# Layer 1's output projections one unit later, and a reordered end of the last job

### What does this kernel compute?

```python
# the mixer of layer 1
...
    qkv = x @ w_qkv + b_qkv
    q, k, v = jnp.split(qkv, [Hq * hd, (Hq + Hkv) * hd], axis=-1)
    q = q.astype(f32).reshape(B, nb, BLK, Hkv, G, hd)
    k = k.astype(f32).reshape(B, nb, BLK, Hkv, hd)
    v = v.astype(f32).reshape(B, nb, BLK, Hkv, hd)
    pad = ((0, 0), (1, 0), (0, 0), (0, 0), (0, 0))
    k_band = jnp.concatenate([jnp.pad(k, pad)[:, :-1], k], axis=2)   # (B,nb,2*BLK,Hkv,hd)
    v_band = jnp.concatenate([jnp.pad(v, pad)[:, :-1], v], axis=2)
    scores = jnp.einsum('bnqhgd,bnjhd->bnhgqj', q, k_band) * (hd ** -0.5)   # (B,nb,Hkv,G,BLK,2BLK)
    qi = jnp.arange(BLK)[:, None]
    jj = jnp.arange(2 * BLK)[None, :]
    rel = jj - BLK - qi                                   # key_pos - query_pos
    valid = (rel <= 0) & (rel > -SWA_WINDOW)
    scores = jnp.where(valid, scores, -jnp.inf)
    sink = sinks.astype(f32).reshape(Hkv, G)[None, None, :, :, None, None]
    m = jnp.maximum(jnp.max(scores, axis=-1, keepdims=True), sink)
    pr = jnp.exp(scores - m)
    denom = jnp.sum(pr, axis=-1, keepdims=True) + jnp.exp(sink - m)
    out = jnp.einsum('bnhgqj,bnjhd->bnqhgd', pr / denom, v_band)
    out = out.reshape(B, S, Hq * hd).astype(x.dtype)
    return out @ w_out + b_out


def sqrelu_mlp(x, w_up, w_down):
    h = jax.nn.relu(x @ w_up)
    return (h * h) @ w_down


def sqrelu_mlp(x, w_up, w_down):
...
    h = x
    for i in range(DEPTH):
        j = i // N_MIXERS
        if i % N_MIXERS == 0:
            mix = gla_mixer(h, gla_w_in[j], gla_w_gk_up[j], gla_b_gk[j], gla_norm_g[j], gla_w_out[j])
        else:
            mix = swa_mixer(h, swa_w_qkv[j], swa_b_qkv[j], swa_sinks[j], swa_w_out[j], swa_b_out[j])
        h = layer_norm(DEEPNORM_ALPHA * h + mix, ln1_g[i], ln1_b[i])
        h = layer_norm(DEEPNORM_ALPHA * h + sqrelu_mlp(h, mlp_w_up[i], mlp_w_down[i]), ln2_g[i], ln2_b[i])
        gate = jax.nn.sigmoid(h @ ple_w_gate[i] + ple_b_gate[i])
        h = h + gate * (p[i] @ ple_w_proj[i])
    return h
```

### What does the change do?

- In layer 1's mixer, wo of row tile t is listed from unit 2t+4 on and no longer from unit 2t+3 on, with a gap of 0 where it was 0.2. The gaps of q1, k1 and v1 are a little smaller, that of the scores of unit 3 is larger, and the projections that are left over after the last unit are three and no longer two.
- The input p of the last job is loaded at the start of that job's main part, into blocks 0 and 1 of the other chain's arena (`ar[0]`), once the down steps of job 14 are done. Before, its load was the last of the steps held back.
- So the held steps are now gb, gt, gb, gt, gb, gt, gb, gb of job 14 (eight steps, none of them a load).
- In the last job the transposes, gt and gb take turns over all eight PSUM banks and no longer over four.
- The last job's row passes are moved: the first to right behind the normalisation of row 0, the second ahead of all the held steps, the third and fourth behind the four transposes. Before, two stood ahead of the held steps and two in the middle of them.

```diff
--- before.py
+++ after.py
@@ -168,7 +168,7 @@
         if hand and i > 3 and i % 2 == 0:
             out.append((("hp", j, i // 2 - 2), 0.2))
     out.append((("gb", j, NT - 1, 1), 1.0))
-    if j + 1 < NJ:
+    if j + 2 < NJ:
         out.append((("lp", j + 1), 0))
     if hand:
         out += [(("hc", j, NT - 1), 0), (("hp", j, NT - 2), 0.3), (("hp", j, NT - 1), 2.0)]
@@ -232,28 +232,29 @@
 def pre1_steps(j):
 
     out = [(("lh", j), 0)]
-    out += [(("q1", j, cc), 0.9) for cc in range(8)]
-    out += [(("k1", j, m), 0.9) for m in range(2)]
-    out += [(("v1", j, t), 0.7) for t in range(NT)]
+    out += [(("q1", j, cc), 0.8) for cc in range(8)]
+    out += [(("k1", j, m), 0.8) for m in range(2)]
+    out += [(("v1", j, t), 0.5) for t in range(NT)]
     out += [(("bo", j, t), 0) for t in range(NT)]
     out.append((("lw", j), 0))
     nu = 2 * NT
     for u in range(nu + 1):
-        if u > 2:
-            t, half = (u - 3) // 2, (u - 3) % 2
-            out.append((("wo", j, t, half), 0.2))
+        if u > 3:
+            t, half = (u - 4) // 2, (u - 4) % 2
+            out.append((("wo", j, t, half), 0))
             if half:
                 out.append((("rst", j, 1, t), 0))
             elif t:
                 out.append((("nrm", j, 1, t - 1), 0))
         if u < nu:
-            out.append((("sc", j, u, 0), 1.0 if u > 2 else 1.8))
+            out.append((("sc", j, u, 0), 1.0 if u > 3 else 1.8))
         if u:
             out += [(("va", j, u - 1), 1.0), (("vb", j, u - 1), 0), (("vc", j, u - 1), 0)]
         if u < nu:
             out.append((("sc", j, u, 1), 1.0))
     out.append((("kv", j), 0))
-    out += [(("wo", j, NT - 1, 0), 1.5), (("nrm", j, 1, NT - 2), 0), (("res", j, 1, 0), 0), (("wo", j, NT - 1, 1), 0.7)]
+    out += [(("wo", j, NT - 2, 1), 1.0), (("rst", j, 1, NT - 2), 0)]
+    out += [(("wo", j, NT - 1, 0), 1.0), (("nrm", j, 1, NT - 2), 0), (("res", j, 1, 0), 0), (("wo", j, NT - 1, 1), 0.7)]
     out += [(("rst", j, 1, NT - 1), 0), (("nrm", j, 1, NT - 1), 0)]
     out += [(("tr", j, 1, q), 0.5 if q else 3.0) for q in range(4)]
     return out + [(("res", j, 1, t), 0) for t in range(1, NT)]
@@ -320,7 +321,7 @@
         if j + 1 < NJ:
             side += pre_steps(j + 1)
         else:
-            side = side[1:]
+            side[0] = (("lp", j), 0)
             side, held = side[:-8], side[-8:]
         main = up_steps(j, 4 * SHARED_UP if j == 1 else 0, 32) + down_steps(j)
         if 2 <= j < 7:
@@ -334,7 +335,9 @@
     rows = [("res", NJ - 1, 2, t) for t in range(NT)]
     held = [s for s, _ in held]
     at = last.index(("tr", NJ - 1, 2, 0))
-    return out + last[:at] + rows[:2] + held[:4] + rows[2:] + held[4:] + last[at:]
+    out.insert(out.index(("nrm", NJ - 1, 2, 0)) + 1, rows[0])
+    last[at + 4:at + 4] = rows[2:]
+    return out + last[:at] + [rows[1]] + held + last[at:]
 
 
 def unit_of(step):
@@ -558,6 +561,10 @@
         def xin(c, kc):
             return blk(c, A_X + kc)
 
+        def p_in(j):
+
+            return pT[:].rearrange("p k t -> p (k t)") if j < NJ - 1 else blk(0, 0, 2)
+
         def gate(c, t):
             return blk(c, A_G + 2 * t, 2)
 
@@ -591,6 +598,9 @@
             k = step[0]
             if k in ("gkl", "da", "v", "q", "k", "ra") and step[1] == 1:
                 side[step] = turn % 4
+                turn += 1
+            elif k in ("tr", "gt", "gb") and step[1] == NJ - 1 and (k != "tr" or step[2] == 2):
+                side[step] = turn % 8
                 turn += 1
             elif k in ("tr", "hp", "gt", "gb", "gkl", "da", "v", "q", "k", "ra", "q1", "k1", "v1"):
                 side[step] = 4 + turn % 4
@@ -727,7 +737,7 @@
                         if due("pT", 16 * N("lp", j)):
                             pe.wait_ge(S["pT"], 16 * N("lp", j))
                         for k2 in range(2):
-                            ins = pe.matmul(ps[b][:], lhsT=pT[:, k2, tile_of(t)], rhs=wpj[:, half_of(half * 2 + k2)], start=(k2 == 0), stop=(k2 == 1))
+                            ins = pe.matmul(ps[b][:], lhsT=p_in(j)[:, k2 * 512 + t * 128:k2 * 512 + t * 128 + 128], rhs=wpj[:, half_of(half * 2 + k2)], start=(k2 == 0), stop=(k2 == 1))
                         ins.then_inc(S["pe_pj"], 1)
                         empty[b] = ("dve_pj", N(*step))
                     elif kind == "hp":
@@ -1519,12 +1529,15 @@
                     elif kind == "lp":
                         _, j = step
                         layer = layer_of(j)
-                        if j:
+                        if j == NJ - 1:
+                            if due("pe_dn", N("dn", j - 1, 1, 3, NT - 1)):
+                                pool.wait_ge(S["pe_dn"], N("dn", j - 1, 1, 3, NT - 1))
+                        elif j:
                             if due("pe_pj", N("gb", j - 1, NT - 1, 1)):
                                 pool.wait_ge(S["pe_pj"], N("gb", j - 1, NT - 1, 1))
                             if due("dve_gt", N("gt", j - 1, NT - 1, 1)):
                                 pool.wait_ge(S["dve_gt"], N("gt", j - 1, NT - 1, 1))
-                        pool.dma_start(out=pT[:].rearrange("p k t -> p (k t)"), in_=pt_d[layer, group_of(j)]).then_inc(S["pT"], 16)
+                        pool.dma_start(out=p_in(j), in_=pt_d[layer, group_of(j)]).then_inc(S["pT"], 16)
                         if j in (0, NG):
                             pool.dma_start(out=wpj[:], in_=wpj_d[layer]).then_inc(S["wpj"], 16)
                             pool.dma_start(out=bgb[:], in_=bgr_d[:, layer * D:(layer + 1) * D]).then_inc(S["bgb"], 16)
```

### Where does the old version spend its time?

One profiled execution on the slowest core, in us unless ns is written; L12 is line 12 of the kernel. 1 busy time (PEld: TensorE's weight loads), 2 busy tenths in 40 slices (PEclk: granted clock), 3 DMA queues, 4 the chain that ended last, 5 costly groups with the idle time before them and its releaser, 6 DMA issues.

```text
span 3231.1 us, 47749 instructions; the slowest of 8 cores (3206.9 to 3231.1 us)
## 1 busy us (share of the span) xinstructions
PE 3098.8 (96%) x15968; PEld 1434.3 (44%) x15968; DVE 1501.6 (46%) x2395; ACT 1556.2 (48%) x2803; POOL 851.7 (26%) x519
## 2 busy tenths in 40 slices
PE   6889999999999999999999999999999999999997
PEld 2444444444444444444444444344444434444443
DVE  3640445445354553545545354553535455453515
ACT  4663345546455464554545445454544535454442
POOL 1330213124131241412305124050412405051222
PEclk9988999999999999999999999999999999999998
DMA  9859876869878798785744836264463626446342
GB/s 289 194 130 188 238 221 153 222 170 239 221 175 219 173 235 228 175 220 167 225 154 144 241 131 220 104 221 152 157 218 137 227 104 221 149 154 215 128 157 82
DMA packets 91342, 597.62 MB, mean 185 GB/s; under 512 B 10496, under 2 KB 11008, under 8 KB 31232
## 3 DMA queue, kind: packets, MB, share of 16 engines
q1 hardware_dynamic: 77184, 498.41, 46.8%
q0 software_dynamic: 13920, 96.15, 17.1%
HBM read 583.18 MB, written 93.85 MB: 210 GB/s over the span
## 4 chain that ended last, share of the span: by engine, by line
PE 81%; DVE 6%; ACT 5%; issue 4%; DMA 2%; POOL 1%; DVEq 0%; ACTq 0%; SPq 0%; POOLq 0%
PE ps L669 25%; PE ps L686 22%; PE ps L895 6%; PE ps L716 6%; PE ps L908 3%; PE ps L781 3%; PE ps L791 3%; PE ps L801 3%; PE ps L701 2%; PE ps L730 1%; DMA lnr_sb<-bor 1%; PE ps L928 1%; PE ps L950 1%; PE ps L918 1%; PE ps L968 1%
## 5 line engine op out<-in xcount | busy, mean ns | idle before, releaser
L669 PE MATMUL ps<-xT,ring 128*128 128x512 bf16 x4096 | 961.1, 384 | 0.7 <-ACT xT L1308 0.4
L686 PE MATMUL ps<-ring,ar 128*128 128x512 bf16 x4096 | 953.3, 382 | 0.1
L669 PEld LDWEIGHTS ps<-xT,ring 128*128 128x128 bf16 x4096 | 399.2, 99 | 469.9 <-issue 56.8
L686 PEld LDWEIGHTS ps<-ring,ar 128*128 128x128 bf16 x4096 | 388.1, 98 | 472.0 <-issue 67.7
L1552 POOL TENSOR_TENSOR h<-h,lnr_sb 128x1024 f32<-128x1024 f32 x128 | 318.1, 2485 | 658.1 <-ACT h L1321 618.3
L1272 ACT ACTIVATE tmpa<-ps 128x512 f32<-128x512 f32 x512 | 302.3, 591 | 375.0 <-PE ps L669 374.7
L1555 POOL TENSOR_TENSOR h<-h,lnr_sb 128x1024 f32<-128x1024 f32 x128 | 315.2, 2463 | 18.9 <-POOL h L1552 0.9
L895 PE MATMUL ps<-ring,xT 128*128 128x512 bf16 x1024 | 240.0, 382 | 42.8 <-DVE xT L1244 36.6
L1003 DVE TENSOR_TENSOR ar<-tmpa,ps 128x512 bf16<-128x512 f32 x128 | 87.9, 686 | 403.5 <-ACT tmpa L1272 403.5
L1276 ACT ACTIVATE ar<-tmpa 128x512 bf16<-128x512 f32 x384 | 241.8, 630 | 37.2 <-ACT tmpa L1272 2.6
L716 PE MATMUL ps<-ring,xT 128*128 128x512 bf16 x1024 | 245.4, 384 | 3.2 <-DVE xT L1043 3.0
(11 more groups left out here) (137 smaller groups left out, 3404.2 us busy)
## 6 DMA issues: line engine op xcount, KB each, us to landing
ring<-wsb SPq DMA_DIRECT2D x354, 1024.0 KB, 7.5
lnr_sb<-lnr POOLq DMA_DIRECT2D x32, 1024.0 KB, 8.6
wsb<-ring SPq DMA_DIRECT2D x26, 1024.0 KB, 14.1
wsb<-ws POOLq DMA_DIRECT2D x23, 1024.0 KB, 15.2
ring<-ws POOLq DMA_DIRECT2D x20, 1024.0 KB, 13.2
h<-x SPq DMA_DIRECT2D x32, 512.0 KB, 16.5
hmid<-h SPq DMA_DIRECT2D x32, 512.0 KB, 8.3
h<-hmid SPq DMA_DIRECT2D x32, 512.0 KB, 12.0
```

Of the source, the lines that this page charges most:

```text
L669: ins = pe.matmul(ps[b][:], lhsT=wt[:, ((m % 4) * 8 + kc) * 128:((m % 4) * 8 + kc + 1) * 128], rhs=xT[c][:, kc, :], start=(kc == 0), stop= ...
L686: ins = pe.matmul(ps[b][:], lhsT=blk(c, kk)[:, tile_of(t)], rhs=wt[:, half_of(kc)], start=(kk == 0), stop=(kk == 31))
```

### How fast was the old version?

| what | value |
|---|---|
| time, median of 3 executions | 3216.89 us (3216.33 to 3218.57) |
| the profiled execution, its own time | 3232.7 us |
| span of its slowest core (core 3), which the rows show | 3231.1 us |
| spans of all its cores | 3206.9 to 3231.1 us |
| TensorE matmul busy | 3098.8 us (96% of the span) |
| VectorE, ScalarE, GpSimd busy | 46%, 48%, 26% |
| TensorE on the chain of work that ended last | 81% |
| granted TensorE clock, core 3 / cores of the other die | 0.985 / 0.992 to 0.993 |
| MLP up steps (L669) and down steps (L686), TensorE busy | 961.1 and 953.3 us |
| layer 1's part from 1700 to 3100 us, TensorE busy | 1356.8 us of 1400 |

### What did the forecast say?

The prediction took TensorE to bound the kernel, so that idle time before its matmuls counts. Its terms, 33 + 7 + 5 = 45 us, took 3217 us to 3172 us, with a range of 3163 to 3187 us.

### Did it help?

Faster: a run takes 1.4% less time than it did.

The changed kernel takes 3170.5 us (median of 4, 3169.9 to 3172.9) where the kernel before takes 3217.7 us (median of 4, 3216.3 to 3219.1): a ratio of 0.9855, with a 95% interval of 0.9838 to 0.9872, or 47.2 us less (41.2 to 52.1 by the interval). The spans of the two profiles differ by 62.8 us, which is more than the gain, since the profile of before shows a core whose granted clock was 0.985 where others had 0.993; comparisons of times here leave disturbed runs out.

A forecast was written before the change was run, and what follows sets the result against it.

The forecast's parts named there:

- TensorE bounds the kernel, so its idle time in front of the projections is on the path.: Layer 1: TensorE is busy 1356.8 of 1400 us, so the idle time in front of its matmuls is what counts.
- 36.6 us of waits removed, 4 given back, minus 33.: Layer 1's output projection: its 36.6 us of waits for the division go, 4 us return as small new waits: minus 33.
- The load of p, minus 7.: End of the last job: TensorE's 7.24 us wait for p goes when p is loaded at the job's start: minus 7.
- Eight banks and moved row passes let the gate projections begin 4 to 7 us earlier, minus 5.: Last job: transposes lose 3.4 us of bank waits, evictions reach ScalarE sooner, gate projections begin 4 to 7 us earlier: minus 5.
- "bank waits": Last job's transposes: 3.4 us of TensorE waiting for PSUM banks, which eight banks were to remove.
- about 1 us for the first row pass: Last job: the first row pass ahead of a normalisation costs about 1 us of the gate projections' earlier begin.
- the last step: End of the last job: eight banks and moved row passes start the gate projections 4 to 7 us earlier, minus 5.
- The way to a slower kernel: Waits return before values or scores, the row pass delays the last transposes, later projections each job's: about 3225 us, chance 0.02.

### Why was the prediction right in its sum, and wrong in one step?

The main cause of the 47.2 us is the later place of layer 1's output projections. With the new list of layer 1's mixer alone the kernel took 3180.1 us against 3217.6 us, 37.5 us less; the delay of one unit with the old gaps already took 29.5 us, and TensorE's waits at the projection fell from 36.6 to 6.1 us.

- *TensorE bounds the kernel, so its idle time in front of the projections is on the path.* Right. With the delay alone the idle time at the projections fell by 30.5 us and that at the scores rose by 3.6 us, and the kernel became 29.5 us faster.
- *36.6 us of waits removed, 4 given back, minus 33.* The mechanism was right, and two wrong sizes cancelled. More came back than 4 us: 6.1 us at the projection and 2.2 us more at the scores. The projection still writes the bank from which VectorE reads the denominators. The prediction took one unit of the trace, where that reading was early enough; once per job VectorE is busy with LayerNorms and reads them late. Against that stands an effect of the new gaps which the sum left out: the same delay with the old gaps took 3188.1 us, 8.0 us more, of which 5.1 us are waits of the transposes for the normalised rows. The prediction named the denser weave only as a source of new waits. By the waits, 30.5 + 5.1 - 2.2 = 33.4 us went away. The 37.5 us measured have an interval of 32.5 to 43.1 us, so they do not show the term to be too small.
- *The load of p, minus 7.* Right. With the early load alone the kernel took 3212.2 us against 3220.8 us, 8.6 us less (interval 4.8 to 12.6), and the stretch behind the last down steps fell from 52.6 to 44.1 us: the wait of 7.2 us, and the slower matmuls behind it.
- *Eight banks and moved row passes let the gate projections begin 4 to 7 us earlier, minus 5.* This step failed. In the changed kernel they begin 1.2 us later behind the down steps than before (19.7 against 18.5 us). With the row passes put back in their old places the end is 1.1 us shorter (44.2 against 45.3 us) at the same total time, 3170.5 us; with four banks instead of eight TensorE waits for the same things, 2.5, 2.2 and 2.0 us. Two things were overlooked. First, the "bank waits" of the transposes were waits for the gates of the held steps (gate steps of the job before, held back to stand ahead of the transposes). With eight banks and the row passes in their old places the transposes waited 3.0 us where the kernel before had 4.8, but the held steps 2.0 us where it had 0.2, and the gate projections began no earlier (18.8 us). More banks do not make the gates faster: ahead of the longest of these waits VectorE itself stood idle for 2.33 us, for ScalarE. Second, the prediction gave about 1 us for the first row pass ahead of the other rows' normalisation. It cost 2.3 us on VectorE: the normalisation of the last row began 1.0 us later, behind ScalarE's part of the pass, and took 2.04 us where it takes 0.80 us with GpSimd idle.

So the last step brought about -1 us for the 5 forecast. The three measured steps, 37.5 + 8.6 - 1.1, make 45 us, and the rest up to 47.2 us is within their intervals. The first two were above their forecasts of 33 and 7 by 6 us in the medians, and not clear of them. That the sum of 45 us came so close is thus partly luck: a step that failed by 6 us, and a give-back that was twice as large as forecast, were made good by gaps that the sum did not count and by what lies within the noise.

The way to a slower kernel, that the projection's wait comes back in front of the scores or values, was real but small: the scores' wait for the exponential went from 0.8 to 3.0 us, and a wait of 2.2 us for a bank that stood at the projection before stands at the values now.

### What carries over to other kernels?

When a static order makes TensorE wait about 1 us at the same consumer in every unit, list the consumer one unit later, and look at what else it shares with the producer (here a PSUM bank), for that sets what remains. Look at the slack around the moved step as well: here the gaps between the steps were worth 8 us. A wait for a bank is a wait for the work that empties it, and the engine that empties it may wait for a third one; here more banks only let TensorE reach its next wait sooner. When a small load stands last in an engine's queue behind long work, give it a dead buffer and issue it early: here that alone gave all that was gained at the end of the last job.

### What did the runs show of the hardware that was not expected?

A VectorE instruction that reads two operands from SBUF, or the one that writes the normalised rows, takes far longer while GpSimd runs a row pass. In the changed kernel, `h<-fbuf,h` takes 2.05 us from 3129.80 on, during the pass that began at 3128.69, and 0.69 us with GpSimd idle; `fbuf<-fbuf,ps`, with one operand in PSUM, takes 0.67 us at 3129.03, during the same pass. The normalisation of a row takes 2.04 us and not 0.80 us, though it reads one operand. The profile books this as busy time of VectorE and not as idle time, so it shows only in the duration of single instructions. The Trainium skill, page "SBUF — State Buffer", section "Who interferes with whom", says that a VectorE instruction with two SBUF inputs contends with a GpSimd instruction that reads SBUF, and that one with at most one SBUF input, outside the modes that use two ports, does not. The two rows of the gates agree with it, 2.05 and 0.67 us; whether the normalisation runs in a mode that uses two ports is not shown here.

TensorE's clock fell behind the short pauses of the last job. In the changed kernel one core had a granted clock of 0.96 from 3124 to 3130 us and, after waits of 2.5 and 2.2 us between the held steps, of 0.50 (the level of 1.2 GHz) from 3130 to 3136 us; from 3136 to 3142 us it was back at 0.97. Another core stood at 0.80 and 0.77 in the last two stretches and ran its first two gate projections in 5.3 us where the first core took 3.6 us. Cores that run the same instructions differ by 1.5 us at their ends for this alone (43.8 and 45.3 us behind the down steps), which is more than the row passes or the banks are worth.
